# The convolution of the value blocks on GpSimd as shifted products, instead of on TensorE with diagonal weights

### Which function is being tuned?

```python
D_MODEL = 1024; BATCH = 4; SEQ = 4096; HEAD_DIM = 64; GDN_WIDTH = 512; CONV_WIDTH = 4; CHUNK = 64; WINDOW = 128

def causal_depthwise_conv(x, w):
    return lax.conv_general_dilated(
        x, w.astype(x.dtype), window_strides=(1,), padding=[(CONV_WIDTH - 1, 0)],
        dimension_numbers=('NWC', 'WIO', 'NWC'), feature_group_count=x.shape[-1])
...
        h = rms_norm(x, norm1_w[l]) * (1.0 + scale1) + shift1
        proj = h @ w_in[l]
        gq, gk, gv, gz, ga, gb, sq, sk, sv = jnp.split(proj, split_points, axis=-1)

        qkv = jax.nn.silu(causal_depthwise_conv(jnp.concatenate([gq, gk, gv], axis=-1), conv_w[l]))
        gq, gk, gv = jnp.split(qkv, 3, axis=-1)
        q_g = l2_norm(heads(gq))
        k_g = l2_norm(heads(gk))
        v_g = heads(gv).astype(jnp.float32)
        ...
        o_g = gated_delta_rule_chunked(q_g, k_g, v_g, g, beta).astype(x.dtype)
        o_g = rms_norm(o_g, gdn_norm_w[l]) * jax.nn.silu(heads(gz))
        ...
        o_s = sliding_window_attention(q_s, k_s, v_s, sinks[l])
        mixed = jnp.concatenate([o_g, o_s], axis=-1) @ w_out[l]
        x = x + gate1 * mixed
        h2 = rms_norm(x, norm2_w[l]) * (1.0 + scale2) + shift2
        ffn = (jax.nn.silu(h2 @ w_gate[l]) * (h2 @ w_up[l])) @ w_down[l]
        x = x + gate2 * ffn
```

### Which lines change?

The `cv` steps of blocks 8 to 11 have no matmul and no PSUM bank any more. GpSimd makes four products of `praw`, shifted by 0 to 3 columns, with the tap's weight of each channel, and adds them in float32, seven instructions for a block, each waiting for the one it depends on. Three sums in turn lie in `taps[0..2]`; ScalarE reads a sum for the SiLU. GpSimd now follows the common order of steps, so that its loads of the later weights and its scaling of w_out are issued between these sums. The halo copy and the transposes of k and v wait for GpSimd and for ScalarE where they waited for TensorE and a bank. Blocks 0 to 7 stay as they were.

```diff
+SHIFTED = range(8, 12)
...
 def psum_uses(step):
 
+    if step[0] == "cv" and step[2] in SHIFTED:
+        return []
...
+        self.shifted = {s: i for i, s in enumerate(s for s in self.steps if s[0] == "cv" and s[2] in SHIFTED)}
...
-        dg = alloc(sA, [128, 48 * 128], BF16)
+        dg = alloc(sA, [128, 32 * 128], BF16)
+        taps = [alloc(sA, [128, 256]) for i in range(4)]
...
+            e.wait_ge(l_const, 16)
+            fold = tile = -1
+            for s in steps:
+                if s[0] == "ada":
+                    ada_passed.add(s[1])
+                    load_later(tile)
+                    if s[1] == 11:
+                        fold = 0
+                elif s[0] == "nx":
+                    tile = s[1]
+                    load_later(tile)
+                    if s[1] + 2 < part.nt and 0 <= fold <= 4:
+                        if fold > 0:
+                            gate_wout(2 * fold - 2)
+                            gate_wout(2 * fold - 1)
+                        fold += 1
+                elif s in o.shifted:
+                    k, n, cc = o.shifted[s], s[1], s[2]
+                    w = part.width(n)
+                    acc = taps[k % 3]
+                    if k >= 3:
+                        e.wait_ge(s_taps_read, k - 2)
+                    b, j = plan[("pj", n, cc)]
+                    e.wait_ge(free_[b], j + 1)
+                    wcol = lambda j: convw[:, cc * 4 + j:cc * 4 + j + 1].to_broadcast([128, w])
+                    e.tensor_tensor(out=acc[:, 0:w], in0=praw3[:, cc, 0:w], in1=wcol(0), op=ALU.mult).then_inc(s_tap, 1)
+                    for j in range(1, 4):
+                        if k or j > 1:
+                            e.wait_ge(s_tap, 7 * k + 2 * j - 1 if j > 1 else 7 * k)
+                        e.tensor_tensor(out=taps[3][:, 0:w], in0=praw3[:, cc, j:j + w], in1=wcol(j), op=ALU.mult).then_inc(s_tap, 1)
+                        e.tensor_tensor(out=acc[:, 0:w], in0=acc[:, 0:w], in1=taps[3][:, 0:w], op=ALU.add)._wait_ge(s_tap, 7 * k + 2 * j).then_inc(s_tap, 1)
...
+                elif st == "cv" and s in o.shifted:
+                    pass
                 elif st == "cv":
...
                 elif st == "kvT":
                     _, pb, filled = fill(s)
-                    bank_read(latest("cv", p, range(4, 12)))
+                    bank_read(latest("cv", p, range(4, 8)))
+                    e.wait_ge(s_taps_read, o.shifted[latest("cv", p, SHIFTED)] + 1)
...
+                elif st == "cv" and s in o.shifted:
+                    k = o.shifted[s]
+                    act(cs3[n % 3][:, s[2], 0:part.width(n)], taps[k % 3][:, 0:part.width(n)], AF.Silu)._wait_ge(s_tap, 7 * k + 7).then_inc(s_taps_read, 1)
...
-                        ccs = range(0 if n - 1 >= part.fp else 4, 12)
-                        b, j = plan[latest("cv", n - 1, ccs)]
+                        c00 = 0 if n - 1 >= part.fp else 4
+                        b, j = plan[latest("cv", n - 1, range(c00, 8))]
                         e.wait_ge(full_[b], j + 1)
-                        bank_read(latest("pj", n - 1, ccs))
+                        e.wait_ge(s_tap, 7 * o.shifted[latest("cv", n - 1, SHIFTED)] + 7)
+                        bank_read(latest("pj", n - 1, range(c00, 12)))
```

More of the change, by code:

```diff
@@ L401, in build_program @@
         praw3 = praw[:, :].rearrange("p (k t) -> p k t", k=12)
-        dg = alloc(sA, [128, 48 * 128], BF16)
-        dg3 = dg[:, :].rearrange("p (k c) -> p k c", k=48)
+        dg = alloc(sA, [128, 32 * 128], BF16)
+        dg3 = dg[:, :].rearrange("p (k c) -> p k c", k=32)
+        taps = [alloc(sA, [128, 256]) for i in range(4)]
         early1 = arena_state["cur"]
@@ L495, in build_program @@
         s_nsq, s_nr, s_xh, s_halo, s_sq = [sem(n) for n in ("nsq", "nr", "xh", "halo", "squares")]
+        s_tap, s_taps_read = sem("tap"), sem("taps_read")
         s_X, s_t, s_e, s_n1, s_lss, s_kn, s_sp, s_g, s_l, s_lh, s_d, s_eg, s_kds = [
@@ L568, in sync_program @@
                 e.wait_ge(st_wob[i], 16 * 4)
-            for key in (("swkv", part.nf - 1), ("ab", part.np - 1), latest("z", part.np - 1, range(4)), latest("cv", part.np - 1, range(12))):
+            for key in (("swkv", part.nf - 1), ("ab", part.np - 1), latest("z", part.np - 1, range(4)), latest("cv", part.np - 1, range(8))):
                 b, j = plan[key]
                 e.wait_ge(full_[b], j + 1)
+            e.wait_ge(s_taps_read, len(o.shifted))
             e.dma_start(out=wob3[:, :, :], in_=wob_d.rearrange("p (k c) -> p k c", k=8)).then_inc(l_wob, 16)
@@ L621, in pool_program @@
                 load_wa(ci)
-            def after_tile(t):
-                if t >= 0:
-                    e.wait_ge(s_xh, rank[("nx", t)] + 1)
             if part.ns == 0:
@@ L631, in pool_program @@
                     e.dma_start(out=win3[:, kc, 1536:2832], in_=win_v[:, kc, 1536:2832]).then_inc(l_wrest, 16)
-                for ci in range(4, 12):
-                    after_tile(2 + ci // 2)
-                    load_wa(ci)
             else:
@@ L638, in pool_program, with load_later, gate_wout @@
                 e.dma_start(out=win3[:, :, 2048:2080], in_=win_v[:, :, 2048:2080]).then_inc(l_wkv, 16)
-                for ci in range(4, 12):
-                    after_tile(ci)
-                    load_wa(ci)
[L642 to L650, removed]
+            ada_after = {ci: ci if part.ns else 2 + ci // 2 for ci in range(4, 12)}
+            later = list(range(4, 12))
+            ada_passed = set(range(4))
+            def load_later(t):
+                while later and ada_after[later[0]] <= t and wa_before[later[0]] in ada_passed:
+                    ci = later.pop(0)
+                    e.wait_ge(s_xh, rank[("nx", ada_after[ci])] + 1)
+                    load_wa(ci)
+                    if part.ns:
+                        if ci == 4:
+                            e.dma_start(out=abias[:], in_=abias_d).then_inc(l_abias, 16)
+                        kc = ci - 4
+                        e.dma_start(out=win3[:, kc, 0:512], in_=win_v[:, kc, 0:512]).then_inc(l_wrest, 16)
+                        e.dma_start(out=win3[:, kc, 1536:2048], in_=win_v[:, kc, 1536:2048]).then_inc(l_wrest, 16)
+                        e.dma_start(out=win3[:, kc, 2080:2832], in_=win_v[:, kc, 2080:2832]).then_inc(l_wrest, 16)
+            def gate_wout(kc):
+                if kc == 0:
+                    e.wait_ge(l_gate[0], 16)
                 e.wait_ge(l_wst[kc % 2], 16 * (kc // 2 + 1))
@@ L654, in pool_program @@
                 e.tensor_tensor(out=wsb[kc % 2], in0=wst[kc % 2], in1=fgate, op=ALU.mult).then_inc(s_wob, 1)
+            e.wait_ge(l_const, 16)
[29 more added lines that the diff above has]
+                        e.tensor_tensor(out=acc[:, 0:w], in0=acc[:, 0:w], in1=taps[3][:, 0:w], op=ALU.add)._wait_ge(s_tap, 7 * k + 2 * j).then_inc(s_tap, 1)
+            assert fold == 5
             def load_block(i):
@@ L763, in pe_program @@
                     bank_read(("pj", n, cc))
-                    e.wait_ge(s_dg, 3)
+                    e.wait_ge(s_dg, 2)
                     w = part.width(n)
@@ L1228, in dve_program @@
             e.wait_ge(l_const, 16)
-            for i in range(3):
+            for i in range(2):
                 tt(dg3[:, 16 * i:16 * i + 16, :], b3(identb[:, :], 128, 16, 128, 1), b3(convw[:, 16 * i:16 * i + 16], 128, 16, 128, 2), ALU.mult).then_inc(s_dg, 1)
```

### What did one profiled run look like?

One profiled execution on the slowest core, in us unless ns is written; L12 is line 12 of the kernel. 1 busy time (PEld: TensorE's weight loads), 2 busy tenths in 40 slices (PEclk: granted clock), 3 DMA queues, 4 the chain that ended last, 5 costly groups with the idle time before them and its releaser, 6 DMA issues.

```text
span 1342.5 us, 45125 instructions; the slowest of 8 cores (1329.2 to 1342.5 us)
## 1 busy us (share of the span) xinstructions
PE 1190.4 (89%) x17683; PEld 784.4 (58%) x17683; DVE 695.2 (52%) x1544; ACT 597.9 (45%) x1452; POOL 80.9 (6%) x125
## 2 busy tenths in 40 slices
PE   1378888888988999999999999689899999999998
PEld 0166666566666777777677776444444455465563
DVE  4114657565656666767678677668522221222222
ACT  1276536554654677787777766125511011010110
POOL 1001101002110000000000000300340000000000
PEclk9679889797778899999999999679899999999999
DMA  6907454423220100100000002916892110200101
GB/s 128 166 26 167 89 102 87 77 66 119 68 94 18 34 19 19 35 19 19 19 19 19 3 3 84 218 65 201 209 217 49 65 61 1 94 1 32 63 1 63
DMA packets 33506, 95.31 MB, mean 71 GB/s; under 512 B 4624, under 2 KB 7824, under 8 KB 31632
## 3 DMA queue, kind: packets, MB, share of 16 engines
q0 software_dynamic: 17168, 36.37, 15.5%
q1 hardware_dynamic: 16128, 55.96, 12.6%
HBM read 111.90 MB, written 16.78 MB: 96 GB/s over the span
## 4 chain that ended last, share of the span: by engine, by line
PE 82%; issue 6%; DVE 5%; DMA 4%; ACT 2%; POOL 0%; DVEq 0%; POOLq 0%; ACTq 0%
PE ps L986 19%; PE ps L758 13%; PE ps L996 9%; PE ps L767 6%; PE ps L842 4%; PE ps L956 4%; PE ps L858 3%; PE ps L856 3%; PE ps L811 3%; DMA arena<-w_in 2%; DMA arena<-w_ada 2%; PE ps L916 2%; PE ps L895 2%; PE ps L697 1%; PE ps L712 1%
## 5 line engine op out<-in xcount | busy, mean ns | idle before, releaser
L986 PE MATMUL ps<-arena 128*128 128x384 bf16 (+1 forms) x1408 | 249.7, 341 | 0.3 <-issue 0.3
L758 PE MATMUL ps<-arena 128*128 128x256 bf16 x1472 | 203.6, 288 | 18.1 <-DMA arena<-w_in 10.1
L986 PEld LDWEIGHTS ps<-arena 128*128 128x128 bf16 x1408 | 138.0, 98 | 111.6 <-issue 2.4
L1161 ACT ACTIVATE arena<-ps 128x384 f32<-128x384 f32 (+1 forms) x88 | 45.5, 517 | 293.3 <-PE ps L986 293.3
L758 PEld LDWEIGHTS ps<-arena 128*128 128x128 bf16 x1472 | 141.9, 103 | 47.8 <-issue 18.7
L1456 DVE TENSOR_TENSOR arena<-arena,ps 128x384 bf16<-128x384 f32 (+1 forms) x88 | 51.8, 588 | 194.8 <-PE ps L986 190.3
L996 PE MATMUL ps<-arena 128*128 128x512 bf16 x572 | 124.1, 379 | 0.0
L1343 DVE TENSOR_TENSOR arena<-arena,ps 128x512 bf16<-128x512 bf16 x128 | 87.7, 685 | 49.4 <-PE ps L858 49.0
L1047 ACT ACTIVATE arena<-ps,arena 128x128 bf16<-128x128 bf16 x256 | 92.3, 475 | 34.1 <-PE ps L744 34.1
L858 PE MATMUL ps<-arena 64*64 64x32 bf16 x2560 | 100.9, 183 | 6.7 <-issue 3.3
L1053 ACT ACTIVATE arena<-ps 128x256 bf16<-128x256 f32 x156 | 59.5, 385 | 101.1 <-PE ps L758 79.4
(11 more groups left out here) (179 smaller groups left out, 1749.5 us busy)
## 6 DMA issues: line engine op xcount, KB each, us to landing
arena<-x SPq DMA_DIRECT2D x45, 512.0 KB, 4.0
arena<-w_ada POOLq DMA_DIRECT2D x12, 1024.0 KB, 9.7
x_rows<-arena SPq DMA_DIRECT2D x13, 512.0 KB, 3.0
arena<-x_rows SPq DMA_DIRECT2D x13, 512.0 KB, 3.2
y<-arena SPq DMA_DIRECT2D x13, 512.0 KB, 2.6
arena<-w_gate POOLq DMA_DIRECT2D x22, 256.0 KB, 10.6
arena<-w_up POOLq DMA_DIRECT2D x22, 256.0 KB, 10.5
arena<-w_down POOLq DMA_DIRECT2D x22, 256.0 KB, 17.9
```

Of the source, the lines that this page charges most:

```text
L758: ins = mm(pt[:, 0:w], win3[:, kc, c0:c0 + 128], hT3[n % 2][:, kc, 0:w], kc == 0, kc == 7)
L986: ins = e.matmul(v3(pt[:, 0:size * 128], size), lhsT=blocks[k][:, kc, :], rhs=oT4[:, t0:t0 + size, kc, :], start=kc == 0, stop=kc == 7)
```

### How fast was the old version?

| What | Value |
|---|---|
| Time, median of 3 (lowest to highest) | 1351.88 us (1348.26 to 1352.52) |
| Profiled execution: its own time | 1344.08 us |
| Profiled execution: span of the slowest core (core 3) | 1342.5 us |
| Spans of all cores | 1329.2 to 1342.5 us |
| Even cores 0, 2, 4, 6 | 1342.5, 1341.9, 1329.2, 1342.4 us |
| Odd cores 1, 3, 5, 7 | 1341.1, 1342.5, 1338.9, 1338.8 us |
| TensorE matmul busy, core 3 | 1190.4 us (89%) |
| VectorE, ScalarE, GpSimd busy, core 3 | 695.2, 597.9, 80.9 us (52%, 45%, 6%) |
| Chain that ended last, core 3 | TensorE 82%, issue 6%, VectorE 5%, DMA 4%, ScalarE 2% |

### What was predicted before the run?

TensorE was taken to bound the mixing stage. Odd cores 40 - 18 - a few us, near -17; even cores 25 times 0.7, again -17; with some load loss, -12 us from 1351.9: 1340 us, range 1315 to 1378.

### What happened to the run time?

New time over old: 1.031, so slower.

The changed kernel takes 1390.8 us (median of 4 runs, 1389.3 to 1394.9) against 1350.1 us, a ratio of 1.031 with a 95% interval from 1.027 to 1.034: 41 us more. Over these four runs the median span of the odd cores is 1385.4 us and that of the even cores 1371.8 us; before, they were about 1341 and 1338 us, so every core is slower, the odd ones by about 44 us and the even ones by about 34. In some executions, of any of these kernels, the cores of a die ran at a lower clock and the launch took 30 us or more longer; every time, median and ratio here leaves those out.

A forecast was written before the change was run, and what follows sets the result against it.

The forecast's parts named there:

- That TensorE bounds the mixing stage: Mixing stage: TensorE, busy 107 to 116 of 120 us, sets the pace; dropped value matmuls give 40 us (odd), 25 (even).
- That GpSimd and VectorE hinder each other by a few us: On odd cores, GpSimd's sums and VectorE's work slow each other, taking a few us off the 40 us gain.
- That the loads issued behind sums cost a little: Loads now issued behind sums lose some time, bringing the forecast gain from near 17 us to 12 us.
- That the late sums cost the odd cores 18 us and the even ones nothing: State-only tiles: last sum 5 us late, 35 us of ScalarE's time over seven pairs, half reaching TensorE; even cores' sums ready.
- That a block's seven instructions take 0.7 us each: GpSimd's price on 256 columns: 0.7 us each with the start, 4.9 us a block, 19 to 20 us a pair.
- The strongest way to the other side: GpSimd's small instructions take 1.2 us or more beside VectorE, 8.4 us a block; ScalarE waits; about 1375 us; slower 0.30.

### Why was the prediction wrong?

The main cause of the measured 41 us is GpSimd's 28 instructions for each pair of tiles, by running beside the other work. Let run on constants, with nobody reading or waiting for them, they took the kernel from 1345.4 to 1370.6 us with TensorE's value convolution in place, and from 1356.0 to 1379.0 us without it: 23 to 25 us. Most of that is VectorE held up: an instruction with two operands in SBUF that starts while GpSimd reads SBUF ends only after GpSimd's (825 ns and more instead of 419). On the odd cores 5 to 11 us of it lie before the first state update. With the matmuls in place, TensorE's waits for the weights w_ada, which GpSimd loads behind its arithmetic, account for 7 of the 11; without them those waits did not grow, and the cause of the 5 is open. The rest is some 10 to 12 us of waits for the sums (1379.0 to 1390.8 us) and 10.6 us that the kernel loses when the matmuls are merely taken away (1345.4 to 1356.0 us), where a gain had been counted on.

- **That TensorE bounds the mixing stage, so that its matmuls are worth 40 us on odd and 25 us on even cores.** This is the step that failed worst, in sign. With the value convolution left out altogether, the odd cores went from 1341.7 to 1348.8 us and the even ones from 1335.9 to 1333.9. The step held in part in the full tiles, where the clock is near 1.00: there the missing matmuls gave 8 us on odd and 10 us on even cores. It was wrong in the state-only stage, the tiles in which an odd core only builds the recurrent state: that stage became 13 us longer. A share of 107 busy us in 120 was taken for a bound; but the granted clock stood at 0.85 there, between its two levels of 1.2 and 2.4 GHz on the mean. Without the value matmuls it fell from 0.84 to 0.74 between 360 and 480 us on an odd core, and TensorE was idle 20 us of the 120 instead of 11. With only their work gone, banks and places kept, it was 0.76, and the kernel took 1358.9 us. That the recurrence, passing from TensorE to VectorE and back, sets the pace of this stage and that the value matmuls filled its gaps is inferred from this; no run stretches or shortens the recurrence alone. The page "TensorE: Matmul & The Clock Gate" of the Trainium skill, in its section "Why this matters for your kernels", advises against idle gaps between bursts of matmuls. The clock that fell as TensorE's idle time grew agrees with it.
- **That GpSimd and VectorE hinder each other by a few us.** This is the term that was mis-sized most: 23 to 25 us in all for the sums run beside the rest. VectorE's product of the state by its decay, both operands in SBUF, went from 419 to 620 ns on the mean, while the update that reads PSUM stayed at 414; VectorE was busy 37 us longer. The mean hides two kinds: the 21 of 64 products that started under a GpSimd instruction took 825 ns or more, the other 43 took 411 to 421. With memsets of the same length in place of the sums the product was back at 419 ns and the even cores at 1334.5 us, where the sums gave 1355.7. The page "SBUF — State Buffer" of the Trainium skill, in the section "Who interferes with whom", says that a VectorE instruction with two SBUF inputs contends with a GpSimd instruction that reads SBUF, and not with one that only writes it; the product, the update and the memsets agree.
- **That the loads issued behind sums cost a little.** It was more on the odd cores. The first pairs are only projected and convolved, and come faster than later ones, so GpSimd's 19 us for a pair lie on the path: on one odd core the chain ran through its sums from 75 to 95 us, a load of the weights w_ada started at 137 instead of 118 us, and the first state update came at 158.7 instead of 137.8 us, half of what this core lost. With memsets that nobody waits for, in place of the sums, it came at 152.7 us, against 140.7 with no such work on GpSimd. The new order of the loads without any sums cost nothing (1345.4 us).
- **That the late sums cost the odd cores 18 us and the even ones nothing.** The total came near, the mechanism did not. ScalarE was idle for sums for 36.6 us on the slowest core, against 35 forecast, all of it before the full tiles; but half of that was to reach TensorE in the state-only stage, and there waiting for the sums cost nothing (428 us with the waits, 432 without). The 12 us that the waits cost the odd cores lie before the first state update (11 us). They also cost 16 us on the even cores, where the fixed order of steps had seemed to leave each sum time enough; ScalarE was idle for sums there for 18.5 us on one of them.
- **That a block's seven instructions take 0.7 us each.** Right: 0.64 to 0.76 us.
- **The strongest way to the other side** was told as instructions of 1.2 us or more, ending at 1375 us. The side was right, the mechanism was not: GpSimd's instructions kept to their price, and VectorE's lengthened. The range to 1378 us left no room for 25 us from the sums beside VectorE and a loss from the missing matmuls together.

### What carries over to other kernels?

Before work is taken from a busy engine, see whether it fills gaps that a chain of dependences leaves: here a busy share near 0.9 beside a granted clock of 0.85 was not a bound, and TensorE with less work just ran slower; beside a clock of 1.00 the same cut did give time. Price each stage by itself. GpSimd is not a free engine beside a busy VectorE: list VectorE's groups with two inputs in SBUF and expect each instruction that starts under a GpSimd instruction to end after it (a third of the products here, so that their mean grew by about half), the more the longer GpSimd's instructions are. Look at the shortest, median and longest of a group and not at its mean alone. See what else GpSimd issues, since its loads then stand behind its arithmetic. Where the start of a kernel runs faster than its steady stage, check that the moved work keeps up there too.

### What did the runs show of the hardware?

- GpSimd on 128x256: 654 ns for bf16 times a weight of each partition, 755 ns for a float32 sum; a memset of 128x768 float32 748 ns.
- VectorE beside GpSimd's sums, on the mean: 128x256 float32 product 419 to 620 ns, the squares of 128x1024 bf16 688 to 949 ns (684 to 1452 ns on an even core), with one PSUM operand unchanged. One by one, the product took 411 to 421 ns when it started beside no GpSimd instruction; when it started under one it ended about 0.28 us after it: 825 to 950 ns under a product or sum, 2.56 us under the 2.5 us scaling of w_out. The kernel before has two such of 2.57 us on an even core, which is why the mean there is 532 ns before and 531 after. Beside memsets the first two are unchanged, but a scaling of 128x1024 float32 from SBUF went from 746 to 875 ns on the mean.
- Less matmul work lowered the granted clock in the state-only stage (0.84 to 0.74 in one stretch of an odd core, 0.87 to 0.90 down to 0.82 to 0.84 over the whole stage) and left it near 1.00 in the full tiles. No run here separates how much of the 10.6 us the clock took and how much other changes of the order.
